# A two-block fp32 model on one core: the first h by halves of tokens, keys turned instead of projected, norm sums added on VectorE, a reordered load queue

## What was changed

The first h is scaled and split for the tokens of the latent half alone, four blocks at a time, then for the context. The two weight splits that pair 0 needs come ahead of it. Pair 0 runs its two tiles side by side, block by block of the contraction. `gk` is no longer projected: its two tiles are transposes of `gktm`. In the norms after the first, VectorE adds up squares and TensorE sums two blocks instead of eight (six instead of eight in the norm behind the experts). The first four weight units of layer 0 are split ahead of its norm, those of layer 1 in the last four units of layer 0's MLP. Four ada halves are issued ahead of the first two MLP loads. One ada chunk gets a bank of its own. In the diff below, hunks that only pass the layer as an argument or shift a semaphore's count are left out.

```diff
...
                 return [(P, 512, 2 * x, 0, "D", dst[:, 2 * x:2 * x + 2, p * 256:(p + 1) * 256], None)
                         for x in range(2)]
             out = [[fm(gq, m, 0.125) for m in range(2)],
-                   tm(gktm, 0) + [fm(gk, m) for m in range(2)]]
-            out += [tm(gv, p) for p in range(2)]
+                   tm(gktm, 0)]
+            out += [tm(gv, 0) + [(P, T, "turned", m, "A", gk[:, m, :], None) for m in range(2)], tm(gv, 1)]
             out += [[(P, 512, 2, 0, "A", rktm[:, 0:2, p * 256:(p + 1) * 256], s)]
                     + [fm(rk, 2 * p + m, s) for m in range(2)] for p in range(2)]
             out += [tm(rv, p) for p in range(2)]
...
         D_TILES_AFTER_OUT = [n_d(proj1_tiles()) + 1 + KT + sum(n_d(proj2_tiles(x)) + KT for x in range(l_ + 1))
                              for l_ in range(2)]
         A_TILES_BEFORE = [n_a(proj1_tiles()), n_a(proj1_tiles()) + n_a(proj2_tiles(0))]
-        ADA = [(0, 0, "slot1", 0), (0, 2, "slot2", 1), (0, 1, "own0", 2), (0, 3, "own1", 0)]
+        ADA = [(0, 0, "slot1", 0), (0, 2, "slot2", 1), (0, 1, "own0", 2), (0, 3, "own1", 3)]
         ADA += [(0, 4 + n, ("own2", "own1")[n % 2], 4 + n % 2) for n in range(7)]
         ADA += [(0, 11, "own1", 5), (1, 0, "own1", 4)]
         ADA += [(1, 1 + n, f"slot{(1, 0, 2)[n % 3]}", n % 3) for n in range(9)]
...
                 halves((2, 12)[layer], (5, 15)[layer])
                 for q in range(3, 7):
                     part_load(q)
+                h0 = (5, 15)[layer]
+                halves(h0, h0 + 2)
                 mlp_load(0, 0)
+                halves(h0 + 2, h0 + 4)
                 mlp_load(0, 2)
-                halves((5, 15)[layer], (12, 24)[layer])
+                halves(h0 + 4, (12, 24)[layer])
                 sp.wait_ge(S("mix2_ready"), layer + 1)
                 sp.wait_ge(S("ya_ready"), layer + 1)
                 mlp_load(0, 3)
...
             def norm_sums(k, n):
                 sq = sq_out if ROLLED.get(k) == "out" else h
-                for t in range(KT):
-                    if k == 3:
-                        pe.wait_ge(S("sq_a"), SQ_AT[k] + (2 * t + 2 if t < 4 else t + 5))
+                if k == 0:
+                    order = range(KT)
+                else:
+                    order = [0, 1, 2, 3, 7, 4] if k == 3 else [0, 7]
+                for x, t in enumerate(order):
+                    if k == 0:
+                        pe.wait_ge(S("sq_a"), min(t + 1, 4))
+                        if t >= 4:
+                            pe.wait_ge(S("sq_d"), t - 3)
+                    elif k == 3:
+                        pe.wait_ge(S("sq_a"), SQ_AT[3] + (2 * t + 2 if t < 4 else 12))
+                        if t >= 4:
+                            pe.wait_ge(S("sq_d"), SQ_D_AT[3] + (4 if t == 7 else 6))
+                    elif t == 0:
+                        pe.wait_ge(S("sq_d"), SQ_D_AT[k] + 6)
                     else:
-                        pe.wait_ge(S("sq_a"), SQ_AT[k] + (t + 1 if k else min(t + 1, 4)))
-                    if k in (0, 3) and t >= 4:
-                        pe.wait_ge(S("sq_d"), t - 3 + (4 if k else 0))
-                    m = mm(PB[SS_BANK[k]][:, 0:n], ones, sq[:, t, 0:n], t == 0, t == KT - 1)
+                        pe.wait_ge(S("sq_a"), SQ_AT[k] + KT)
+                    m = mm(PB[SS_BANK[k]][:, 0:n], ones, sq[:, t, 0:n], x == 0, x == len(order) - 1)
                 m.then_inc(S("ss"), 1)
             def bank_free(n):
...
             ada_columns()
             for i in range(2, ADA_FIRST):
                 ada_step(i)
-            ada_columns()
+
+            def first_parts(p, k):
+                return tuple(unit1(v, 2 * p + k // 4)[:, k % 4, :] for v in (w1_hi, w1_lo))
+
+            first = proj1_pairs()[0]
+            for _, _, _, _, owner, _, _ in first:
+                tiles.add(owner)
+            pe.wait_ge(S("w_lo_ready"), 2 + LEAD)
+            for k in range(KT):
+                if k == 1:
+                    ada_columns()
+                pe.wait_ge(S("h_split"), k + 1)
+                w = first_parts(0, k)
+                for x, (_, N, _, col, _, _, _) in enumerate(first):
+                    m = split_product(PB[x][:, 0:N], tuple(v[:, col:col + P] for v in w),
+                                      (hh1[k][:, 0:N], h_lo[k][:, 0:N]), k == 0, k == KT - 1)
+                    if k == KT - 1:
+                        m.then_inc(S("tile_in"), 1)
             for c in range(2):
                 used[c] += (4, 3)[c]
             for p, pair in enumerate(proj1_pairs()):
                 pe.wait_ge(S("w_lo_ready"), 2 * p + 2 + LEAD)
                 for x, (_, N, tt, col, owner, _, _) in enumerate(pair):
+                    if p == 0:
+                        continue
                     t = tiles.add(owner)
                     bank_free(t)
+                    if tt == "turned":
+                        pe.wait_ge(*tiles.emptied(len(proj1_pairs()[0])))
+                        for y in range(2):
+                            m = nc.tensor.transpose(PB[t % 4][:, y * P:(y + 1) * P], gktm[:, y, col * P:(col + 1) * P], ident)
+                        m.then_inc(S("tile_in"), 1)
+                        continue
+                    if p == 1 and x == 1:
+                        pe.wait_ge(S("cx_split"), KT)
                     for y in range(1 if tt is None else 2):
                         for k in range(KT):
-                            if p == 0 and x == 0:
-                                pe.wait_ge(S("h_split"), k + 1)
-                            w = tuple(unit1(v, 2 * p + k // 4)[:, k % 4, :] for v in (w1_hi, w1_lo))
+                            w = first_parts(p, k)
                             if tt is None:
                                 m = split_product(PB[t % 4][:, 0:N], tuple(v[:, col:col + P] for v in w),
                                                   (hh1[k][:, 0:N], h_lo[k][:, 0:N]), k == 0, k == KT - 1)
...
                 A(h[:, t, :], resid[:, t, :], ACT.Square).then_inc(S("sq_a"), 1)
             act.wait_ge(S("set_up"), 2)
             norm_sqrt(0, N2)
-            ada_out(0, 1)
+            ada_out(0)
             def w1_high(u):
                 if u % 4 == 0:
...
                     act.wait_ge(S("tile_in"), PAIR_END[(u - NWB) // 2])
                 A(unit1(w1_hi, u), unit1_raw(u), ACT.Copy).then_inc(S("w_hi_ready"), 1)
-            for u in range(2):
-                w1_high(u)
-            norm_high(0, 0, 2)
+            def first_high(first, s_):
+
+                c_ = slice(s_ * T, (s_ + 1) * T)
+                for k in range(first, first + 4):
+                    act.wait_ge(S(("h_scaled", "cx_scaled")[s_]), k + 1)
+                    A(hh1[k][:, c_], h[:, k, c_], ACT.Identity, bias=modv[:, 0, k, s_:s_ + 1]) \
+                        .then_inc(S(("h_hi_ready", "cx_hi")[s_]), 1)
+
+            w1_high(0)
+            w1_high(1)
+            ada_out(1)
+            first_high(0, 0)
             ada_out(2)
-            norm_high(0, 2, 4)
-            for u in range(2, NWB):
-                w1_high(u)
+            first_high(0, 1)
             ada_out(3)
-            norm_high(0, 4, KT)
+            first_high(4, 0)
+            w1_high(2)
+            w1_high(3)
+            first_high(4, 1)
             n = 0
             for p, pair in enumerate(proj1_pairs()):
                 if p == 2:
...
                 if layer:
                     norm_sqrt(k0, T)
-                for j in range(NWB):
-                    w_high(j)
                 if layer == 0:
+                    for j in range(NWB):
+                        w_high(0, j)
                     A(rm[:, 9:10], eps_t, ACT.Sqrt)
                     act.wait_ge(S("rr_var"), 1)
                     A(rs[:, 0:T], rs[:, 0:T], ACT.Sqrt).then_inc(S("rms"), 1)
...
                             for dt in (2 * q, 2 * q + 1):
                                 act.wait_ge(S("y_out"), 64 * layer + 56 + dt + 1 + 4)
                                 A(h[:, dt, 0:nx], resid[:, dt, 0:nx], ACT.Square).then_inc(S("sq_a"), 1)
+                            if layer == 0:
+                                w_high(1, n - 12)
                         if n < 8:
                             act.wait_ge(S("h1_sq"), 32 * layer + 8 * i + n + 1)
                             A(h1_hi[c][:, q, 0:nf], h1[:, c, q, 0:nf], ACT.Copy).then_inc(S("h1_hi_ready"), 1)
...
                 link(V.reciprocal(rs[:, 0:n], rs[:, 0:n]))
                 return norm_apply(k, n)
+            def add_square(k, t):
+
+                sq = sq_out if ROLLED.get(k) == "out" else h
+                dve.wait_ge(S("sq_a"), SQ_AT[k] + t + 1)
+                dve.wait_ge(S("sq_d"), SQ_D_AT[k] + t - 1)
+                tt(sq[:, 0, 0:T], sq[:, 0, 0:T], sq[:, t, 0:T], ALU.add).then_inc(S("sq_d"), 1)
+
             TAPS_AT = [0]
             d_out = [n_d(proj1_tiles()) + 1 + KT]
             V.memset(csil, 0.0).then_inc(S("set_up"), 1)
...
```

(100 more changed lines are left out.)

4 lines of the change are left out of this document (2 added, 2 removed).

## What the kernel has to compute

```python
def first_block(x, c, ctx, ...):
    hc = rmsnorm(ctx) * (1 + mod_c[1]) + mod_c[0]
    ctx_states = context_states(hc, w_in, ...)          # keys, values, gates: final states only
    h = rmsnorm(x) * (1 + mod[1]) + mod[0]
    x = x + mod[2] * token_mixer(h, w_in, ..., ctx_states)   # gated linear attention + retention
    h2 = rmsnorm(x) * (1 + mod[4]) + mod[3]
    x = x + mod[5] * expert_choice_ffn(h2)              # 16 experts, 32 tokens each, FF = 1408
    return rmsnorm(x)
# then a second model of two layers on the result and a second context; in each layer:
#   h = rms_norm(x) modulated; projections; conv, attention, gating; out-projection; x += gate * out
#   h = rms_norm(x) modulated; MLP with squared relu, D_FF = 4096;             x += gate * mlp(h)
# and a final rms_norm
```

## Baseline

| | before |
|---|---|
| median of three runs | 1867.15 us |
| the profiled execution | 1867.38 us, span 1865.5 us |
| TensorE (PE) busy | 1709.5 us, 92% of the span |
| VectorE (DVE) busy | 860.8 us, 46% |
| ScalarE (ACT) busy | 556.6 us, 30% |
| mean granted clock of TensorE | 0.962 |
| DMA | 526.59 MB, mean 282 GB/s |
| chain that ended last | PE 64%, DMA 28%, DVE 4%, ACT 2% |

### Its profile

One profiled execution on the slowest core, in us unless ns is written; L12 is line 12 of the kernel. 1 busy time (PEld: TensorE's weight loads), 2 busy tenths in 40 slices (PEclk: granted clock), 3 DMA queues, 4 the chain that ended last, 5 costly groups with the idle time before them and its releaser, 6 DMA issues.

```text
span 1865.5 us, 30637 instructions
## 1 busy us (share of the span) xinstructions
PE 1709.5 (92%) x13086; PEld 1300.5 (70%) x13086; DVE 860.8 (46%) x1571; ACT 556.6 (30%) x975; POOL 63.6 (3%) x116
## 2 busy tenths in 40 slices
PE   6999988899989889889989997988999998989998
PEld 3879866655545455555545555858999987689998
DVE  4213543333562211211211126966777786567775
ACT  3133411421320200000000004545544544454443
POOL 0000000100000000000000000000000000000000
PEclk8999978999999999999999999989999999989999
DMA  9653653599999999999999997453454353534430
GB/s 391 267 226 140 266 236 134 207 425 424 426 425 423 425 424 425 425 424 425 425 425 425 425 423 299 162 204 136 142 184 170 145 193 135 205 136 181 181 135 23
DMA packets 60213, 526.59 MB, mean 282 GB/s; under 512 B 6458, under 2 KB 9786, under 8 KB 22208
## 3 DMA queue, kind: packets, MB, share of 16 engines
q1 hardware_dynamic: 45936, 471.18, 62.5%
q0 software_dynamic: 14160, 53.70, 7.2%
HBM read 523.80 MB, written 1.05 MB: 281 GB/s over the span
## 4 chain that ended last, share of the span: by engine, by line
PE 64%; DMA 28%; DVE 4%; ACT 2%; issue 1%; SPq 0%; DVEq 0%; ACTq 0%
PE bank L829 64%; DMA big<-in_w_exp_down 12%; DMA big<-in_w_exp_up 10%; DMA big<-in_w_exp_gate 5%; DVE big L2064 1%; DMA big<-in_w_ada 1%; DMA big<-in_ada_half 1%; DVE h_lo L2095 0%; DVE big L2747 0%; DVE w_lo L2064 0%; DVE big L2088 0%; DVE big L2102 0%; DVE big L2480 0%; ACT big L1850 0%; PE bank L1283 0%
## 5 line engine op out<-in xcount | busy, mean ns | idle before, releaser
L829 PE MATMUL bank<-big 128*32 128x352 f32 (+11 forms) x7470 | 1010.8, 421 | 121.2 <-DMA big<-in_w_exp_down 32.2
L829 PEld LDWEIGHTS bank<-big 128*32 128x32 f32 (+6 forms) x7470 | 612.8, 145 | 503.4 <-issue 285.9
L829 PE MATMUL bank<-h_lo,w_hi 128*128 128x256 f32 (+1 forms) x1568 | 450.5, 287 | 0.0
L829 PE MATMUL bank<-h_hi,w_hi 128*128 128x256 f32 x1408 | 403.4, 287 | 22.6 <-DVE h_lo L2095 14.0
L829 PE MATMUL bank<-h_hi,w_lo 128*128 128x256 f32 x1408 | 402.6, 286 | 0.0
L2064 DVE TENSOR_TENSOR w_lo<-big,w_hi 128x1024 fp32r<-128x1024 f32 x212 | 257.7, 1224 | 135.4 <-ACT w_hi L2034 55.9
L829 PEld LDWEIGHTS bank<-h_lo,w_hi 128*128 128x128 f32 x1568 | 305.1, 195 | 0.7
L829 PEld LDWEIGHTS bank<-h_hi,w_hi 128*128 128x128 f32 x1408 | 272.9, 194 | 27.7 <-issue 18.3
L829 PEld LDWEIGHTS bank<-h_hi,w_lo 128*128 128x128 f32 x1408 | 271.0, 192 | 0.7
L2064 DVE TENSOR_TENSOR big<-big 128x256 f32<-128x256 f32 (+5 forms) x185 | 99.6, 545 | 209.9 <-ACT big L1884 145.4
L2034 ACT ACTIVATE w_hi<-big 128x1024 fp32r<-128x1024 f32 x120 | 126.5, 1054 | 96.9 <-PE bank L829 96.9
(11 more groups left out here) (250 smaller groups left out, 1128.9 us busy)
## 6 DMA issues: line engine op xcount, KB each, us to landing
big<-in_w_exp_gate SPq DMA_DIRECT2D x64, 1408.0 KB, 21.8
big<-in_w_exp_up SPq DMA_DIRECT2D x64, 1408.0 KB, 22.2
big<-in_w_exp_down SPq DMA_DIRECT2D x48, 1536.0 KB, 22.7
big<-in_mlp_w SPq DMA_DIRECT2D x32, 2048.0 KB, 7.8
big<-in_w_in SPq DMA_DIRECT2D x17, 2048.0 KB, 8.7
big<-in_u_w POOLq DMA_DIRECT2D x64, 512.0 KB, 9.2
big<-in_w_ada SPq DMA_DIRECT2D x12, 2048.0 KB, 12.7
big<-in_ada_w SPq DMA_DIRECT2D x12, 2048.0 KB, 9.3
```

What stands on the lines that cost most here:

```text
L829: return nc.tensor.matmul(o, l, r, start=start, stop=stop)
```

## Expected

TensorE was taken to bound the kernel at the edges between stages, with the experts following the weight stream. The terms 4 + 5 + 2.8 + 5 + 3.4 + 4, about 24 us, took 1867 to 1843 us, range 1833 to 1854.

## Timing with the edit

Faster: a run takes 1.2% less time than it did.

The kernel takes 1844.39 us (median of 4 runs, 1841.61 to 1845.76) against 1867.29 us for the kernel before in the same session (1859.76 to 1867.84). The ratio is 0.9875, with a 95% interval of 0.9856 to 0.9894: 23 us less. The forecast was 1843 us.

What follows compares the result with a forecast made beforehand.

Steps and rivals of the forecast that it cites:

- the opening: Pair 0 at the kernel's start: by blocks, token half alone needed, starts 1.5 to 2 us earlier, regains clock earlier: 4 us.
- The turned keys: Key tiles in the projections: 48 matmuls, 5.8 us, go; four transposes and their wait give back about 1: 5 us.
- Between the layers: Wait for layer 1's first low half: moved weight splits save 2.4 us, perhaps 1 more of slow clock; 4.9 with norm.
- The forecast's rival: Added squares and early splits overfill VectorE beside last MLP units, first h's context half late, clock falls: 1870 us.
- The added squares: 256-wide norm sums: 1.5 us each before experts, before layer 1, at end; 0.3 behind each output projection: 5 us.
- the six sums behind the experts: Norm behind the experts: 512-wide sums take 11.10 us for 32 instructions, of which a quarter goes: 2.8 us.
- The first statement of the forecast: Experts follow the weight stream, which starts only when the first stages are over, so time saved before it is passed on.
- The ada halves: Layer 1's attention: ada halves issued ahead of the MLP weights remove most of the 4.49 us wait: 4 us.

## Review

### Why the prediction was right, and where its steps were wrong

The time was right: 1843 us forecast, 1844.39 measured, faster by 1.25% as forecast. But its parts were not all of the right size, and misses of 4 to 6 us on either side cancelled: that the sum came out so near is luck.

**The main cause: the opening, counted with 4 us, brought 10.** The opening is the first h made for the latent tokens alone, with two weight splits ahead of it instead of four, and pair 0, the first two tiles of the projections, run block by block. Pair 0 ends at 45.08 us after the change and at 55.30 before. With the opening alone put back, the kernel took 1855.81 us, 0.9912 of the kernel before in the same session where the whole change has 0.9875, and pair 0 ended at 53.93: 8.9 us are the new opening. With only the order of the two tiles put back it ended at 47.28, so block by block is worth 2.2 us and the rest of the opening, the first h, 6.7.

The forecast saw the gain in TensorE's order and in its clock, with a start 1.5 to 2 us earlier. Those two did bring about 4.5 us: 2.2 for the order and 2.3 for the clock, since the last 27 products behind the first tile's last block took 5.63 us before and 3.36 with only the tile order put back. What it left out is the larger part: the last low half of the tokens came 5.5 us earlier (44.1 against 49.6 us). Four weight splits (4.63 us on VectorE) stood ahead of the second modulation, which came at 42.17 us before and at 39.82 after, and each block waited for the context's half as well. With the opening put back TensorE stood still for 3.61 us in the middle of the first tile and then ran at 1.2 GHz until 52 us; in the trace of before the granted clock stood at 0.50, which is the same 1.2 GHz, from about 31.5 to 54.7 us. So the last 27 products took 4.55 us in the one and 5.63 in the other, and that 1.1 us of the 2.3 is luck of the execution. Pair 0 began 4.05 us earlier, and 2.5 us of that are the 24 ada instructions ahead of it, 5.44 us at the lower clock before and 2.91 after; the end was set by the low halves and not by this start. The halves and the moved splits were not taken apart by a run.

**The turned keys, counted with 5 us, gave 5.1 up to the gates and 3.7 to the end of the stage.** With the keys projected again the same gate matmuls came 5.1 us later, and the kernel took 1848.09 us (0.9894 of the kernel before). With turned keys 1.5 us of it was lost right behind the gates, where the granted clock fell to 0.50 for about 3 us in unchanged code. It fell there in five of six traces with turned keys and in neither of the two with projected keys. So 3.7 us is the better value of the two, and why the clock falls stays open.

**Between the layers the forecast was 4.9 us, and nothing came.** The weight splits did leave the path: the wait for the first low half fell from 6.37 to 4.09 us. But the sums in front of it got a wait of 3.61 us. The splits were counted as free work beside the last MLP units, and VectorE's busy time there allows that. What counts is the order: low split, residuals with their adds, squares, high split, low split again is a ring of 3.78 us over two engines, against TensorE's 2.88 us a unit. With the early splits taken out and the adds kept, the stretch from the last MLP product to layer 1 was 8.45 us instead of 9.78; with the adds taken out and the early splits kept it was 8.43; with neither, in the kernel before, 9.98. So each alone saves 1.5 us and the two together 0.2, which is the step that failed: their gains were added up. Of what the second costs, about 0.9 us is the clock, since the sums of two behind the 3.61 us wait took 2.08 us at a granted clock of 0.50 instead of 1.13. The forecast's rival named this, that adds and splits overfill VectorE there, but priced it with the whole gain; its other half, a late context half of the first h, did not come.

**The added squares were counted with 5 us, the six sums behind the experts with 2.8.** Without the adds in five norms the kernel took 1842.41 us, at the ratio of the change. From the last product ahead of each norm they are worth 1.5 us behind layer 0's output projection (8.64 us against 7.17) and 0.9 behind layer 1's (7.75 against 6.88), where 0.3 each was forecast; 1.5 at the end (11.87 against 10.40), as forecast; minus 1.35 between the layers beside the early splits; and nothing in front of the experts, where 1.5 was forecast. That last step failed as a mechanism. The experts' weights are issued when the output projection's last product is done, ahead of that norm; from there the stream sets the pace. From the issue of the first expert's weights to the last scatter it takes 791.3 us with sums of eight and with sums of two, and from the sums behind the projections 829.0 and 828.9. The first statement of the forecast, that the stream starts only when the first stages are over, holds for the projections and not for the norm. The six sums behind the experts gave 1.6 us. The forecast took a quarter off the 11.10 us of 32 instructions, but only 16 of these were sums (10.1 us), and four of them went. The lower clock covered the first 6.5 us of the sums in both traces, so that what went was sums at the full clock, 0.43 us each.

**The ada halves, 4 us, brought 0.2 in the profiled execution.** The wait of 4.49 us went away as forecast, but in its place more of the work ran at the lower clock. With the old order of the load queue the wait was 4.57 us and the stretch of the attention 55.6 us, against 55.4 without it: 6.3 us of work ran at a granted clock of 0.50 there, against 15.7. Of the six traces without the wait the other two long ones took 54.9 and 55.4 us, and three took 51.2 to 51.4, where the clock came back after about 7 us instead of 15 to 16. What the new queue is worth on average stays open between 0.2 and 4.3 us.

**What the forecast left out** is in layer 0: 5.7 us up to its MLP where 0.3 were counted. Of these, 1.5 are the norm behind its output projection. Another 3.7 are its attention, where the work behind the same wait of 6.02 and 6.01 us ran at a granted clock of 0.50 from 1217 to 1232 us before and from 1201 to 1208 after. The last 0.5 lie ahead of it: a wait of 1.83 us for a low split in front of its third unit is gone, since all four splits now come ahead of the norm, but after the change the first products ran at 0.50 until about 1133 us, which took most of it back. In layer 1, from the output projection to the MLP, it was 2.6 us where 0.3 were counted: 1.2 the norm and 1.4 again the clock, at 0.50 for about 3 us before and at 1.00 after. The 3.7 and 1.4 us of the clock stand in the one pair of traces and no edit was made for them, so they are taken for luck of that pair; the spans do differ by 25.8 us where the medians differ by 22.9.

The Trainium skill, "TensorE: Matmul & The Clock Gate", section "What's actually happening", says that the point at which the clock rises at a kernel's start is run-variable, so that the same kernel shows a different number of slow matmuls each time. The traces show the same in the middle of a kernel: the same code behind nearly the same wait (4.3 to 5.3 us) stayed at 1.2 GHz for 7 to 16 us.

### What to carry to other kernels

Before a piece of work is called hidden, follow its place in each engine's order: busy shares that add up to less than the bottleneck's can still form a ring that is longer than its step, and the ring, 3.78 us against 2.88 here, sets the time. Two changes that each take 1.5 us off the same gap need not take off 3: here they took 0.2 together. Where the first consumer waits, as at the start of this kernel, serve it alone (its half, its two weight units) and let everything else stand behind it; that moved its last input 5.5 us forward here. And ask for each saved microsecond in front of a DMA stream whether the stream waits for that step; here it waited for the projection, and the norm behind it was free.

### What the runs showed of the hardware

A wait that is taken away next to a slow stretch of TensorE need not bring its length: 4.57 us of waiting left the stretch 0.2 us longer than without, since the work at the lower clock fell from 15.7 to 6.3 us with it. The granted clock fell to 0.50 for about 3 us in the middle of dense projections, behind eight matmuls that use 33 rows of the array (3.79 us), in four traces, among them that of the kernel after, and for 7 us in a fifth; in the traces of before, with the keys projected and with pair 0 tile by tile it stayed at 1.00 there, behind the same eight matmuls. The attention of layer 1 took 51.2 to 55.4 us in six traces with the same code there, long where the clock stayed low for 15 to 16 us and short where it did for 7, so the span of a single trace can't price a term of 4 us.
